# Sample rows in the mixer's first block, attention weights loaded over spent mixer weights, v computed by weight tile, no barriers

### What is the reference?

```python
# layer A (D = 1024, A_WIDTH = 2048, 8 groups, chunks of 128 rows)
xn = rms_norm(h, norm_g)
u, v, gate = split(xn @ w_in, 3)            # w_in: 1024 x 6144
v = rms_norm(v, v_norm_g)                   # also an output for the sample rows
z = einsum('gij,bnjgc->bnigc', tril(w_s), v_chunks) + b_s
h = h + (u * z * silu(gate)) @ w_out        # w_out: 2048 x 1024
# a sample row is alone in its chunk: z = w_s[:, 0, 0] * v + b_s[:, 0]

# layer B (16 heads of 64, 4 K/V heads)
k, v = split(rms_norm(h, kv_norm) @ w_kv, 2); k = rotary(k)
q, gate = split(rms_norm(h, norm_b) @ w_in_b, 2); q = rotary(q)
h = h + (window_attention(q, k, v, sinks) * silu(gate)) @ w_out_b
y = rms_norm(h, final_norm)
```

### Which lines change?

- The 16 sample rows are taken with block 0. Per v weight tile a fifth group of matmuls serves them; in each of the sixteen steps their gate and u are computed with the weights as the stationary operand and 16 columns; their product with w_out stands at the end of block 0. Their gating and bias run once over all sixteen steps together.
- v is computed weight tile by weight tile (all four chunks on one tile, then the next), its copy out of PSUM moves from ScalarE to VectorE, and one norm chain serves four chunks.
- The mixing product of step cc is issued after gate and u of step cc+1. The fronts of the next block's chunks are placed between the products with w_out. The first of those products waits for each of the sixteen y tiles by itself.
- Both barriers go. SBUF places are given by address, and a new tile takes over the waits of the tiles that lay there. Layer B's first load of a chunk waits for that chunk's store to h1s.
- All seven 1,024 x 512 tiles of layer B's weights (one of w_kv, four of w_in_b, two of w_out_b) go over mixer tiles that block 3 is done with: four after v of block 3, two after its fifth step, one after its ninth.
- At the start the x rows and the first v tile are loaded ahead of the small constants; the second half of w_out is loaded once the sample's v rows, which lie in its place, have been stored.

The diff, cut to its core:

```diff
+            if o_lo < lo + n and lo < o_hi:
+                if o.w is not None and tt.r.get(o.w[0], 0) < o.w[1]:
+                    tt.r[o.w[0]] = o.w[1]
+                for h, v in o.r.items():
+                    if tt.r.get(h, 0) < v:
+                        tt.r[h] = v
+        self.placed.append((lo, lo + n, tt))
         return tt
-
-    def add_dsem(self, tt):
...
+    def group(self, fns, reads=(), writes=(), late=()):
...
+        late = dict(late)
+        for i, f in enumerate(fns):
+            if i in late:
+                self._wait(eng, eng, self._deps(eng, late[i], ()))
             ins = f()
...
-    def barrier_all(self):
...
+            WT = [None] * 12
+            for i in (4, 5, 6, 7, 0, 8, 1, 9, 2, 10, 3, 11):
+                WT[i] = fw.sb(f"WA{i}_", [128, 8, 512], BF16, sb_all)
+                if i == 1:
+                    b_lo = sb_all.lo
+            WA = WT
...
+            h1T = [T(f"h1c{i}") for i in range(NT + 1)]
+
+            ra = Region(sb_all.lo, sb_all.hi)
+            WO = [fw.sb(f"WO{i}_", [128, 16, 512], BF16, ra) for i in range(2)]
...
+            xss = TV(hs[0], hs[0].ap)
+            vraws = TV(hs[1], hs[1].ap[:].bitcast(BF16))
+            wo1f = WO[1].ap[:].rearrange("p a b -> p (a b)").bitcast(F32)
+            gvrow = TV(WO[1], wo1f[:, 0:AW])
+            vf32 = TV(WO[1], wo1f[:, AW:2 * AW])
...
+            pac = [0]
+            npa = [7]
+
...
+            def load_wa(i):
+                fw.dma(pool, WA[i][:], w_in_v[:, :, i * 512:(i + 1) * 512], WA[i], writes=[WA[i]])
+
+            load_wa(4)
+            fw.dma(sp, xs[1][:], xp[128:256, :], xs[1], writes=[xs[1]])
+            fw.dma(sp, xss[0:NS, :], xsm[:, :], hs[0], writes=[xss])
+            load_wa(5)
+            fw.dma(pool, cmask[:], cmask_d[:, :], cmask, writes=[cmask])
+            fw.dma(pool, wsTm[:].rearrange("p g i -> p (g i)"), wsT_d[:, :], wsTm, writes=[wsTm])
+            fw.dma(pool, btile[:].rearrange("p g i -> p (g i)"), bs_d.partition_broadcast(128), btile, writes=[btile])
+            for i in (6, 7, 0, 8, 1, 9, 2, 10, 3, 11):
+                load_wa(i)
+            fw.dma(pool, WO[0][:], w_out_v[:, :, 0:512], WO[0], writes=[WO[0]])
+            fw.dma(sp, gvrow[0:NS, :], gv_row.partition_broadcast(NS), WO[1], writes=[gvrow])
...
-                            front_stats(x_rows, c + 2, nt, sample)
-                        if c + 1 < nch:
-                            front_T(c + 1, nt)
-                        ckpt('s_xT' if sample else 'xT')
-                        for cb in range(4):
-                            pvb = next_pa()
-                            wt = WA[4 + cb]
-                            fw.group([lambda k=k: P_.matmul(pvb[0:nt, :], xTc[c][:, k, 0:nt], wt[:, k, :],
-                                                            start=(k == 0), stop=(k == 7)) for k in range(8)],
-                                     reads=[xTc[c], wt], writes=[pvb])
-                            fw.op(act, lambda: S.activation(out=vraw[c][0:nt, cb * 512:(cb + 1) * 512], in_=pvb[0:nt, :],
-                                                            func=AF.Square, accum_out=ssv[0:nt, cb:cb + 1]),
-                                  reads=[pvb], writes=[vraw[c], ssv])
-                            fw.op(act, lambda: S.activation(out=vraw[c][0:nt, cb * 512:(cb + 1) * 512], in_=pvb[0:nt, :],
...
-                for blk in range(4):
-                    nf = (lambda blk=blk: block_prologue(xrows(blk + 1), 4, 128, False)) if blk < 3 else None
-                    layer_a_block(xrows(blk), lambda c, blk=blk: h1s[(blk * 4 + c) * 128:(blk * 4 + c + 1) * 128, :],
-                                  4, 128, False, pre_done=(blk > 0), next_front=nf)
-                ckpt('blockA')
-                fw.barrier_all()
...
-                layer_a_block(lambda c: xsm[:, :], lambda c: h1s[SEQ:SEQ + 128, :], 1, 128, True)
-                ckpt('sampleA')
-                fw.barrier_all()
...
+            def front_load(blk, c):
+                xb = xs[c % 2]
+                r0 = (blk * 4 + c) * 128
+                fw.dma(sp, xb[:], xp[r0:r0 + 128, :], xb, writes=[xb])
...
+            def v_part(c, cb):
+                pvb = next_pa()
+                wt = WA[4 + cb]
+                fw.group([lambda k=k: P_.matmul(pvb[:, :], xTc[c][:, k, :], wt[:, k, :],
+                                                start=(k == 0), stop=(k == 7)) for k in range(8)],
+                         reads=[xTc[c], wt], writes=[pvb])
+                fw.op(act, lambda: S.activation(out=junk[:], in_=pvb[:], func=AF.Square,
+                                                accum_out=ssv[:, 4 * c + cb:4 * c + cb + 1]),
+                      reads=[pvb], writes=[junk, ssv])
+                fw.op(dve, lambda: V.tensor_copy(out=vraw[c][:, cb * 512:(cb + 1) * 512], in_=pvb[:]),
+                      reads=[pvb], writes=[vraw[c]])
+
+            def v_sample(cb):
+                pvb = next_pa()
+                wt = WA[4 + cb]
+                cs = slice(cb * 512, (cb + 1) * 512)
+                fw.group([lambda k=k: P_.matmul(pvb[0:NS, :], xTs[:, k, :], wt[:, k, :],
+                                                start=(k == 0), stop=(k == 7)) for k in range(8)],
+                         reads=[xTs, wt], writes=[pvb])
+                fw.op(act, lambda: S.activation(out=vf32[0:NS, cs], in_=pvb[0:NS, :], func=AF.Copy),
+                      reads=[pvb], writes=[vf32])
+                fw.op(act, lambda: S.activation(out=junk[0:NS, :], in_=pvb[0:NS, :], func=AF.Square,
+                                                accum_out=ssvs[0:NS, cb:cb + 1]), reads=[pvb], writes=[junk, ssvs])
+                fw.op(dve, lambda: V.tensor_copy(out=vraws[0:NS, cs], in_=pvb[0:NS, :]), reads=[pvb], writes=[vraws])
+
+            def v_finish():
+                fw.op(dve, lambda: V.reduce_sum(out=sv4[:], in_=ssv[:].rearrange("p (c b) -> p c b", c=4), axis=AX.X),
+                      reads=[ssv], writes=[sv4])
+                fw.op(dve, lambda: V.tensor_scalar(out=sv4[:], in0=sv4[:], scalar1=1.0 / AW, scalar2=EPS,
+                                                   op0=ALU.mult, op1=ALU.add), reads=[sv4], writes=[sv4])
+                fw.op(act, lambda: S.activation(out=sv4[:], in_=sv4[:], func=AF.Ln), reads=[sv4], writes=[sv4])
+                fw.op(act, lambda: S.activation(out=rsv4[:], in_=sv4[:], func=AF.Exp, scale=-0.5),
+                      reads=[sv4], writes=[rsv4])
+                for c in range(4):
+                    fw.op(dve, lambda: V.tensor_scalar(out=wss[c][:], in0=wsTm[:], scalar1=rsv4[:, c:c + 1], scalar2=None,
+                                                       op0=ALU.mult), reads=[wsTm, rsv4], writes=[wss[c]])
+
+            def v_sample_finish():
+                n = NS
+                fw.op(dve, lambda: V.reduce_sum(out=ssv1[0:n, :], in_=ssvs[0:n, :], axis=AX.X), reads=[ssvs], writes=[ssv1])
+                rstd_from_ss(ssv1[0:n, 0:1], tmv, rsv, n, AW)
+                fw.op(dve, lambda: V.tensor_tensor(out=wsss[0:n], in0=identb[0:n, 0:n].unsqueeze(1).broadcast_to([n, 8, n]),
+                                                   in1=w00[0:n].unsqueeze(2).broadcast_to([n, 8, n]), op=ALU.mult),
+                      reads=[identb, w00], writes=[wsss])
+                fw.op(dve, lambda: V.tensor_scalar(out=wsss[0:n], in0=wsss[0:n], scalar1=rsv[0:n, 0:1], scalar2=None,
+                                                   op0=ALU.mult), reads=[wsss, rsv], writes=[wsss])
+                fw.op(dve, lambda: V.scalar_tensor_tensor(out=vf32[0:n, :], in0=vf32[0:n, :], scalar=rsv[0:n, 0:1],
+                                                          in1=gvrow[0:n, :], op0=ALU.mult, op1=ALU.mult),
+                      reads=[vf32, rsv], writes=[vf32])
+                fw.dma(sp, nav[:, :], vf32[0:n, :], WO[1], reads=[vf32])
+                fw.dma(pool, WO[1][:], w_out_v[:, :, 512:1024], WO[1], writes=[WO[1]])
+
+            pgu = bk[7]
+
+            def gate_up(cc, sample):
+                wu = WA[cc // 4]
+                wg = WA[8 + cc // 4]
+                co = (cc % 4) * 128
+                pg, pu = next_pa(), next_pa()
+                for pt, w_ in ((pg, wg), (pu, wu)):
+                    fw.group([lambda k=k: P_.matmul(pt[:], w_[:, k, co:co + 128], xT[:, k, :],
...
+                    for o, w_ in ((0, wg), (16 * NS, wu)):
+                        fw.group([lambda k=k: P_.matmul(pgu[:, o + cc * NS:o + (cc + 1) * NS], w_[:, k, co:co + 128],
+                                                        xTs[:, k, :], start=(k == 0), stop=(k == 7)) for k in range(8)],
+                                 reads=[w_, xTs], writes=[pgu])
+                sg_, y_ = sgb[cc % 2], yTc[cc]
+                fw.op(act, lambda: S.activation(out=sg_[:], in_=pg[:], func=AF.Silu), reads=[pg], writes=[sg_])
+                fw.op(dve, lambda: V.tensor_tensor(out=y_[:], in0=pu[:], in1=sg_[:], op=ALU.mult),
```

(139 more changed lines are left out.)

449 lines of the change are left out of this document (169 added, 280 removed).

### Where does the old version spend its time?

How to read it: one execution, slowest core, us unless ns; L and a number is a source line. 1 busy time by engine, 2 the same in 40 slices (tenths; PEclk the granted TensorE clock), 3 DMA queues, 4 the chain that set the end, 5 groups by cost and what they waited for, 6 DMA issues and landing times.

```text
span 1168.6 us, 16379 instructions; the slowest of 8 cores (1157.6 to 1168.6 us)
## 1 busy us (share of the span) xinstructions
PE 901.1 (77%) x5374; PEld 458.1 (39%) x5374; DVE 370.1 (32%) x863; ACT 489.4 (42%) x970; POOL 204.8 (18%) x229
## 2 busy tenths in 40 slices
PE   0699899989999899984836877777778777776433
PEld 0244444444444344432612444443444343433221
DVE  0123322332233223311412344333333334334223
ACT  2361318120821164101414656565555555555221
POOL 5003200320023001310332233111111111111100
PEclk9899899999999899987967888888887889888555
DMA  9999541003200220012979243111111111135000
GB/s 145 185 185 158 78 162 55 1 1 126 91 1 1 79 103 1 2 46 100 131 149 117 19 55 55 38 37 37 37 38 37 38 37 37 37 82 127 37 1 3
DMA packets 57859, 77.90 MB, mean 67 GB/s; under 512 B 22544, under 2 KB 46640, under 8 KB 57568
## 3 DMA queue, kind: packets, MB, share of 16 engines
q0 software_dynamic: 46288, 44.18, 21.8%
q1 hardware_dynamic: 11488, 32.69, 10.3%
HBM read 85.86 MB, written 21.95 MB: 92 GB/s over the span
## 4 chain that ended last, share of the span: by engine, by line
PE 68%; ACT 9%; DMA 7%; DVE 7%; issue 4%; POOL 4%; DVEq 0%; ACTq 0%; POOLq 0%; SPq 0%
PE ps_pa L446 11%; PE ps_pa L411 10%; PE ps_pa L375 10%; PE ps_pa L414 10%; PE ps_pp L673 6%; PE ps_pp L632 5%; PE ps_pp L645 4%; DMA sb_WSH<-w_in_a 4%; PE ps_pp L610 3%; POOL sb_og L762 3%; DMA sb_mcur<-mcur 3%; ACT L256 2%; ACT sb_PT L704 2%; ACT sb_ysB L680 2%; DVE sb_qT L666 2%
## 5 line engine op out<-in xcount | busy, mean ns | idle before, releaser
L375 PE MATMUL ps_pa<-sb_WSH,sb_xT 128*128 128x512 bf16 x544 | 128.9, 399 | 11.5 <-DMA sb_WSH<-w_in_a 10.0
L436 POOL TENSOR_TENSOR sb_yT<-sb_zzb,sb_usg 128x512 bf16<-128x512 bf16 (+1 forms) x80 | 80.5, 1007 | 319.7 <-DVE sb_zzb L431 300.1
L411 PE MATMUL ps_pa<-sb_xT,sb_WA 128*128 128x512 bf16 (+1 forms) x640 | 130.9, 347 | 1.0 <-issue 0.6
L414 PE MATMUL ps_pa<-sb_xT,sb_WA 128*128 128x512 bf16 (+1 forms) x640 | 130.7, 347 | 0.0
L446 PE MATMUL ps_pa<-sb_WO,sb_yT 128*128 128x512 bf16 x544 | 126.3, 397 | 4.7 <-POOL sb_yT L436 4.7
L421 ACT ACTIVATE sb_sgb<-ps_pa 128x512 bf16<-128x512 f32 (+1 forms) x80 | 42.6, 533 | 189.6 <-PE ps_pa L411 178.8
L423 DVE TENSOR_TENSOR sb_usg<-ps_pa,sb_sgb 128x512 bf16<-128x512 f32 (+1 forms) x80 | 48.9, 611 | 149.3 <-PE ps_pa L417 140.2
L704 ACT ACTIVATE sb_PT<-ps_pS 128x512 bf16<-128x512 f32 x124 | 71.6, 594 | 39.0 <-PE ps_pS L699 37.2
L375 PEld LDWEIGHTS ps_pa<-sb_WSH,sb_xT 128*128 128x128 bf16 x544 | 54.6, 102 | 79.9 <-issue 23.8
L446 PEld LDWEIGHTS ps_pa<-sb_WO,sb_yT 128*128 128x128 bf16 x544 | 55.1, 102 | 74.1 <-issue 15.5
L414 PEld LDWEIGHTS ps_pa<-sb_xT,sb_WA 128*128 128x128 bf16 x640 | 57.9, 98 | 60.4
(11 more groups left out here) (156 smaller groups left out, 1331.0 us busy)
## 6 DMA issues: line engine op xcount, KB each, us to landing
h1s<-sb_hsA POOLq DMA_DIRECT2D x17, 512.0 KB, 3.0
sb_hsB<-h1s SPq DMA_DIRECT2D x17, 512.0 KB, 4.3
sb_WA<-w_in_a POOLq DMA_DIRECT2D x8, 1024.0 KB, 73.3
sb_xs<-xp SPq DMA_DIRECT2D x16, 512.0 KB, 5.6
sb_hsA<-xp SPq DMA_DIRECT2D x16, 512.0 KB, 3.8
yp<-sb_ysB POOLq DMA_DIRECT2D x16, 512.0 KB, 4.8
sb_WSH<-w_in_a POOLq DMA_DIRECT2D x4, 1024.0 KB, 30.4
sb_WO<-w_out_a POOLq DMA_DIRECT2D x2, 2048.0 KB, 109.4
```

The lines of the kernel that those rows point to most:

```text
L375: fw.group([lambda k=k: P_.matmul(pvb[0:nt, :], xTc[c][:, k, 0:nt], wt[:, k, :], start=(k == 0), stop=(k == 7)) for k in range(8)], reads= ...
L411: fw.group([lambda k=k: P_.matmul(pg[:, 0:N], wg[:, k, co:co + 128], xT[:, k, 0:N], start=(k == 0), stop=(k == 7)) for k in range(8)], rea ...
L414: fw.group([lambda k=k: P_.matmul(pu[:, 0:N], wu[:, k, co:co + 128], xT[:, k, 0:N], start=(k == 0), stop=(k == 7)) for k in range(8)], rea ...
L436: fw.op(pool, lambda: G.tensor_tensor(out=yT[:, cc, 0:N], in0=zz_[:, 0:N], in1=us_[:, 0:N], op=ALU.mult), reads=[zz_, us_], writes=[yT])
```

### How fast was the old version?

| | |
|---|---|
| time, median of 3 runs | 1169.89 us (1167.43 to 1172.62) |
| profiled execution, span of its slowest core | 1168.6 us |
| spans of the eight cores | 1157.6 to 1168.6 us |
| granted TensorE clock, mean, by core | 0.872 to 0.892 |
| TensorE matmuls busy | 901.1 us (77%), 5374 instructions |
| ScalarE, VectorE, GpSimd busy | 489.4, 370.1, 204.8 us |
| DMA of the eight tiles sb_WA from w_in_a, median from issue to landing | 73.3 us |
| granted clock from 0 to 60, 260 to 380 and 800 to 1080 us | 0.91, 0.98, 0.86 |

### Did it help?

The kernel now needs 5.6% less time.

The changed kernel took 1107.45 us (median of 4 executions, 1104.52 to 1107.66), against 1171.26 us for the kernel before beside it: ratio 0.944, 95% interval 0.942 to 0.947, about 65 us less. The range of the prediction (1068 to 1108) holds this by half a microsecond at its upper end; 1084 was forecast, a gain of 86. In some executions of these kernels the cores of a die are granted a lower clock and take longer; the times and ratios given here are of the others.

A forecast was written before the change was run, and what follows sets the result against it. TensorE was taken to set layer A's pace, except at the start and around the sample block, where it waits. 1169.9 - 71 + 4 - 17 - 5 = 1081, plus 3 for new waits: 1084 us, 8 in 10 between 1068 and 1108.

The forecast's parts named there:

- the end of v: Block 0: v by weight tile leaves about 9 us of work after the fourth tile, ending near 58 us instead of 75.
- The chance of 0.97 for faster: Whole kernel: probability given to a time more than 0.5% faster than the kernel before.
- -71: Between block 3's products with w_out and layer B's first transpose: the whole stretch of 71 us goes.
- block 0 ends 4 us later than before in sum: Block 0: sample matmuls of 7.6 and 7.7 us, against 17 us back from v, of which 5 are returned.
- the sample's four v groups: Block 0: the sample rows' v matmuls fall into the wait for weights, so no time was counted for them.
- the 5 us given to a wait for the gate's tiles: Block 0 after v: gate tiles not there yet, so 5 of the 17 us won on v are given back.
- The fronts between the products and the waits for single y tiles: Layer A: 4.9 us removed at each of three turns, 3 us before block 3's products; 17 us in sum.
- The mask's 5 us: The wait of 5.4 us for the mask goes, counted as 5 us in the sum.
- The rivals for slower: Lower clock in layer A and colliding weight loads in block 3, together about 1176 us; chance of slower 0.015.
- A lower clock in a denser layer A: Layer A without pauses gets clock 0.86 instead of 0.98; 400 us of matmuls stretch by some 55; slower has chance 0.015.
- the weight loads in block 3: Block 3: layer B's weight loads collide with x and h traffic, layer B starts 35 us late; slower has chance 0.015.

### Why was the prediction right in direction and 23 us too low?

Forecast were 1084 us, a gain of 86; measured were 1107.45 against 1171.26 us, a gain of 64. Direction and main cause were right. The range reached up to 1108 us and held the result by half a microsecond; with the end of v forecast 31 us too early, that is luck.

**The main cause of the gain.** Before, 71.0 us lay between the last product of the mixer and the first transpose of layer B: the 16 sample rows padded to 128 as a block of their own between two barriers (54.8 us), and then a barrier, a load and a norm (16.2 us). After the change this stretch is 3.0 us long, and the sample rows cost about 22 us in block 0 (four v groups of 1.73 us, 0.40 us in each of sixteen steps, 1.8 us of mixing, 7.2 us of w_out). The chance of 0.97 for faster rested on this, and -71 was forecast where -68.0 came. What of it belongs to what, by runs that put one thing back:

- with a barrier between the layers again, 16.4 us of idle at the turn instead of 3.0, and 13.9 us more on the four cores whose granted clock (0.90) matched that of the changed kernel (1116.8 against 1102.9 us);
- with the sample rows apart again but slim (16 columns, no barrier, load not exposed), 8 us more (ratio 0.951 against 0.944, intervals that just touch), of which 4 stand in the traces ahead of layer B; that pass takes 34 us, the old one 54.8. The rest of the old one is in its trace: 14.7 us idle until its first transpose, behind the barrier, and 20.8 us from its first gate product to its first product with w_out, with 128 columns, where the pass with 16 columns takes 10.6;
- with the last three weight tiles loaded behind the mixer again, 7 us more (ratio 0.950), which is the wait of 7.5 us for a mask queued behind them.

These three were not run together, and no run padded the rows to 128 again: that share is read from the traces, not shown by a run. Nor were the placing of the fronts, the waits for single y tiles, or the copy's move to VectorE put back alone.

**The step that failed: the end of v in block 0.** The prediction said that with v taken by weight tile, only 9 us of work is left when the fourth tile lands near 49 us, so v ends near 58 us, and block 0 ends 4 us later than before in sum. v ended at 89.5 us and block 0 25.3 us later. The tiles were not late: in the changed kernel the first was used at 19.6 us, and the fourth had landed at 47.3. The term left out the order in which ScalarE gets its work. In the changed loop the norm of chunk c+1 is issued behind the squares of chunk c's first v product, and the first of these products waits for the weights. So norm, transposes, copy, product and squares run one after the other, in four rounds of about 10.1 us with 4.6 us of TensorE work, part of it at half the clock (8 matmuls in 3.57 us, 1.89 once warm). The kernel before issued the norm two chunks ahead. With all five norms issued ahead of the first squares, and three of the five transposes ahead of the first product, v ended at 64.3 us, block 0 at 170.5, and the kernel took 1083.12 us (ratio 0.924 against 0.944), 24 us less. That is the size of the whole shortfall of 23 us. The order could have been read from the diff: a program for several engines must be read once per engine, in issue order.

**A second term in it, hidden by a third.** The prediction let the sample's four v groups fall into the wait for weights, at no cost. With the chain gone there was no such wait to fall into: TensorE stood idle for only 0.7 us between 24.9 us and the end of v, the four groups took 7.3 us of it, and v ended at 64.3 us, 6 us later than forecast. Against that, the 5 us given to a wait for the gate's tiles never came in any run. The two errors cancel, so that the mended kernel lands within a microsecond of 1084 us is in part luck.

By the Trainium skill, "Perfetto Trace Analysis", Tensor Engine Instruction, ScalarE, VectorE and GpSimd take their instructions strictly in order, while TensorE can pull weight loads ahead of matmuls. The trace agrees for ScalarE: it sat idle for 13.81 us ahead of the squares, until 23.24 us, although the next norm could run, as it did at 9.5 us where it was issued first.

**A half-measure misleads.** With the norm issued only one chunk ahead, the kernel gained 6 us by the ratios, where the chain theory had said 25 and its rival, late weight tiles, below 8. By the number alone the rival would have won. The trace showed no wait for a gate tile, and still the same 4.05 us wait for ScalarE at each chunk: the chain had lost a link, not been broken.

**The other terms.** The fronts between the products and the waits for single y tiles were to give 17 us: 4.9 us at each of three turns between blocks, and 3. Blocks 1 to 3 became 17.0 us shorter (367.6 to 350.6 us), but that the two numbers agree is luck. Only two of the three turns lie in these blocks, and TensorE's waits fell there from 12.8 to 4.0 us, so by 8.8. Most of the rest is clock, which the forecast had not counted: behind a pause the granted clock was lower (0.93 over the 30 us behind the first of the two), and a block's 128 products with w_out took 29.3 to 30.7 us instead of 27.6, about 6 us over the three blocks. The mask's 5 us: layer B's first scores now start 20.5 us behind its first transpose (25.2 before), which is 4.7; over all of layer B 2.5 us are left of it, less than the cores of one kernel differ by. The second half of w_out, reloaded late, was not waited for.

**The rivals for slower.** A lower clock in a denser layer A did not come: it was granted 1.00 in blocks 1 to 3 (0.97 before). Nor did the weight loads in block 3 disturb it: TensorE was busy 115.8 of 117 us there, at 110 GB/s.

### What carries over to other kernels?

When a loop is reordered so that work waits for data that lands late, write down each engine's own order and look for what now stands behind the late item; anything ready should be issued ahead of it, and far enough ahead to break the cycle, not by one. A small group of rows that runs as its own pass cost little for being apart here (4 to 8 us) and, by the traces, much more for padding, an exposed load and barriers; joined with a block, little but its matmuls remained. Small constants that a stage needs first go ahead of large weights in their queue. And a total that comes out right does not vouch for its terms: compare stretch by stretch.

### What did the runs show of the hardware?

Matmuls of 16 columns, each with its own weights of 128 x 128, run at 25 ns each (8 in 0.20 us, from 96.98 us to the start of the next group), against 216 ns for 512 columns: the sample's gate and u cost 0.40 us a step, the prompt's 3.46. By the Trainium skill, "TensorE: Matmul & The Clock Gate", Back-to-back issue gap, any matmul of 1 to 64 columns takes the issue floor of about 25 ns; the trace agrees, with the weight load inside it.

A small load that was issued behind large ones on GpSimd's queue landed late: 25.9 us for a mask of 128 KB behind three tiles of 1 MB, 32.3 us behind the same three in the kernel before, 5.2 us without them.

A short pause of TensorE cost more than its length. A pause of 4.86 us in the kernel before was followed by 30 us at a granted clock of 0.93, in which 128 matmuls of 512 columns took 29.3 us, 1.7 us more than at the full clock.
